# Retention gate tiles as fp32 products in column strips, with half of the decode row folded on VectorE

## The chip, the cores and the metric

One Trainium2 chip, all 8 cores, one launch. Each core works on its own 64 prompt tokens and on one decode token, and reads its own copies of the weights from HBM. The cores exchange nothing. The metric is the device time of the slowest core in microseconds: the median of the runs before is 366.3 us (3 runs, 366.16 to 366.45).

Engine names as in the rows: PE is TensorE, PEld its weight loads, DVE is VectorE, ACT is ScalarE, POOL is GpSimd, SP is SyncE, which issues the weight DMAs.

## The reference, cut to what matters

```python
rq, rk, rv, rg, qa, ckv, kr, gr, gm = split_cols(rms_norm(h) @ w_in)     # one projection, nine parts
o_ret, s_new = retention_chunk(rq, rk, rv, s_prev, log_gamma)            # retention branch
o_mla = mla_decode(q, c, kr, cache_ckv, cache_krope, page_table)         # latent attention; decode reads 32 cache pages
r = (silu(rg) * rms_norm(o_ret)) @ w_ret_o                               # rg: the retention gate, 1024 channels
m = o_mla @ w_mla_o
h = h + (sigmoid(gr) * r + sigmoid(gm) * m) @ w_out
h = h + relu(rms_norm(h) @ w_up)**2 @ w_down
```

The change touches only how `rg` and `silu(rg)` are computed. All data are fp32. `x` enters a product without its row norm: the factor `r` of the row (1/rms) is put on the result, so silu of a gate value z is `(z*r) * sigmoid(z*r)`.

## The kernel before, in words

**Weights.** All weights come as tiles of 128 partitions by 2048 (1 MB). `STREAM` lists them in the order of use; `FIRST` (also `G`) gives the first tile of a kind. The retention gate is tiles `rg` 0 to 3: tiles 0 and 1 give channels 0 to 511 (each holds four blocks of 128 rows of the contraction), tiles 2 and 3 channels 512 to 1023. After them come `gr` (4) and `gm` (4), the gates of the two branches. `Ring` assigns each tile a buffer (`slot`), and SP issues a tile's DMA as soon as the tile that was in that buffer is used (`ring.used`, and `ring.folded` where VectorE uses it too).

**Two ways to multiply by a weight tile.** Tiles before `Ring.SPLIT` are split: ScalarE rounds the tile to fp32r (`split_hi`, L223), VectorE takes the rest (`split_lo`, L228), and the helper `tile` on TensorE does three fp32r products per block (L500 to L502; 12 of 512 columns for a tile), for all 66 own rows at once (64 prompt tokens, the decode token, one spare). Tiles from `SPLIT` on are multiplied in plain fp32: the helper `strips` (L515) puts the 64 prompt tokens on two strips of 64 columns of the array, one for each half of the tile's 512 channels. The decode token is then a row of its own. A block of it goes either to TensorE on four strips of 32 columns (`new_row`, L524; `on_pe` says how many of a tile's four blocks), or to VectorE, which adds weight times scalar into a `fold` buffer (`fold`, L1555 and L1558); a few small products over the 128 partitions of the fold buffer (`sums` L544, `add_folded` L531) finish that row.

**The loop around the gates.** `WORK` is a list written once and walked by PE, ACT and DVE in the same order. It interleaves the 12 gate tiles (`gate` 0 to 11: `rg`, `gr`, `gm`) with the 32 cache pages of the decode attention: gates 0, 1, 2, 3, 4 stand before pages 0, 2, 5, 7, 10, gate 5 before page 13. Every engine works its queue in order.

- A `page` on PE is 12 products of 260 columns (L487 to L489) into one of two bank pairs, then the transposes of the page three places further on (`turn_page`, L742). ACT squares a page's keys (`k_squares`, L1272), copies its scores (`page_s_nope`) and rounds the page to come (`page_t_hi`); DVE sums the squares (`page_ssq`, L1620) and takes the rounding rest (`page_t_lo`, L1562).
- All gates are summed in the same PSUM bank, `bank(4)`. So the first tile of a pair of tiles waits until the result of the pair before has been read: `gate(2)` and `gate(4)` wait for `silu_done` 1 and 2, which DVE sets after its `silu` instruction (L1582) in gates 1 and 3. From `gate(6)` on the wait is for ACT's sigmoid alone (`sig_done`).
- ACT's sigmoid of a pair of `rg` tiles (L1245) stands in gates 1 and 3 (66 by 512); that of `gr` and `gm` (`gate_out`, L1250 and L1251) in the `WORK` entry `sums`, two pages after the second tile of the pair. The first sigmoid needs a load of ScalarE's function table.

**Before the loop** stand the retention results, `results(0)` to `results(3)` on PE (L703 to L708), which ACT copies out (`o_tok`), with `new_state(h)` on PE (L717) and DVE (L1538). Among them ACT and DVE split the tiles to come, `rv` and then `rg` 0 to 2; `rg` 3 is split within the loop, at `turn` 0. `page` 1 also waits until DVE has set `sn_ready` 4, after `new_state(3)`, and `own_x`, the fp32 copy of the own tokens, is loaded after the DMA of `rg` tile 2 and scaled by DVE in gate 2.

Of the kernel before, what the change touches and what calls it, by code (L numbers as in the profile page):

```python
# [231 lines left out]
def program(nc, inputs, outputs):  # L232
# [821 lines left out]
    def scalar(act):  # L1054
# [185 lines left out]
        def gate(n):  # L1240
            g = G["rg"] + n
            if n in (1, 3):
                c = n // 2
                act.wait_ge(ring.used, g + 1)
# [114 lines left out]
    def vector(dve):  # L1359
# [207 lines left out]
        def gate(n):  # L1567
            g = G["rg"] + n
            if n == 0:
# [8 lines left out]
            if n % 2 and n < 4:
                c = n // 2
                gated = silu[:, c * 512:(c + 1) * 512]  # L1580
                dve.wait_ge(sig_done, c + 1)
# [6 lines left out]
            if n == 2:  # L1588
                dve.wait_ge(tables_in, 48)
                V.tensor_tensor(own_x[:], own_x[:], wide(const("gmix"), OWN), ALU.mult).then_inc(own_set, 1)  # L1590
            if n >= 4:
# [501 lines left out]
```

## Time and profile before

| | us |
|---|---|
| median of 3 runs | 366.3 |
| the profiled execution | 367.15 |
| its span, core 7, the slowest | 365.4 |
| spans of cores 0 to 7 | 362.7, 363.9, 364.0, 361.5, 364.4, 364.7, 363.2, 365.4 |
| mean granted TensorE clock, core 7 | 1.000 |

| core 7 | busy us | share |
|---|---|---|
| PE | 345.1 | 94% |
| DVE | 267.1 | 73% |
| ACT | 137.4 | 38% |
| POOL | 39.0 | 11% |

The span runs from a core's first to its last instruction; the time of an execution has 1.75 us around it (367.15 - 365.4). In the span, the loop of gates and cache pages stands from about 129 to 218 us, the rest of the attention and the branch products from there to 270, the MLP to the end. In the chain of work that ended last, PE has 74% and DVE 15%.

### The profile page before, as it was taken

Reading aid. Unit: us, or ns where it says so; the run is one execution under the profiler, and the core shown is the slowest. Engines: PE = TensorE matmul, PEld = TensorE weight load, DVE = VectorE, ACT = ScalarE, POOL = GpSimd, SP = SyncE. Lnnn points to the kernel's source line nnn. Section 1 sums busy time; section 2 is a strip of 40 time slices with the busy share of each in tenths; the row PEclk is TensorE's granted clock in tenths of the full one; section 3 lists DMA queues with packets and bytes.
Section 4 is the critical chain, followed back from the end, with each engine's and each line's share of the span. In section 5 each row is a group of like instructions: output and inputs, shape, how many; then the busy total and the mean of one; then the engine's idle time right before and its main releaser. Section 6 shows DMA issues by size and latency. Waiting matters only on the chain.

```text
span 365.4 us, 7578 instructions; the slowest of 8 cores (361.5 to 365.4 us)
## 1 busy us (share of the span) xinstructions
PE 345.1 (94%) x3068; PEld 261.7 (72%) x3068; DVE 267.1 (73%) x480; ACT 137.4 (38%) x313; POOL 39.0 (11%) x54
## 2 busy tenths in 40 slices
PE   0699999999999989999999999999999999999996
PEld 0599996458889868798788888566766655555553
DVE  2760699998886477699788898657212899999965
ACT  0858539575246679344334432030110111111100
POOL 0001319523005060000000000000000000000000
PEclk9999999999999999999999999999999999999999
DMA  7999738329007999789544429379677999999901
GB/s 156 341 336 353 272 116 241 119 69 315 37 2 231 310 296 333 232 289 333 189 154 138 145 74 314 139 235 309 228 268 226 351 332 337 346 341 342 351 32 29
DMA packets 15347, 84.59 MB, mean 232 GB/s; under 512 B 3118, under 2 KB 3792, under 8 KB 7120
## 3 DMA queue, kind: packets, MB, share of 16 engines
q1 hardware_dynamic: 14160, 79.39, 65.3%
q0 software_dynamic: 1152, 4.72, 3.9%
q8 instruction: 24, 0.39, 0.4%
q14 instruction: 11, 0.09, 0.1%
HBM read 83.15 MB, written 0.95 MB: 230 GB/s over the span
## 4 chain that ended last, share of the span: by engine, by line
PE 74%; DVE 15%; ACT 4%; issue 3%; DMA 2%; DVEq 0%; SPq 0%; ACTq 0%
PE pair L515 25%; PE pair L524 6%; PE pair L487 4%; PE pair L488 4%; PE pair L489 4%; PE pair L855 3%; DVE ring_lo L228 3%; PE pair L665 2%; PE pair L835 2%; DMA x_raw<-in_x_t 2%; DVE ret_keys_sin L1422 2%; PE pair L554 2%; PE pair L742 2%; PE pair L555 2%; PE pair L556 2%
## 5 line engine op out<-in xcount | busy, mean ns | idle before, releaser
L228 DVE TENSOR_TENSOR ring_lo<-ring_raw,ring_hi 128x2048 fp32r<-128x2048 f32 (+3 forms) x18 | 34.8, 1937 | 13.2 <-ACT ring_hi L223 13.2
L487 PE MATMUL pair<-wq_hi,page_t_hi 128*128 128x260 f32 x128 | 38.6, 301 | 0.3 <-issue 0.3
L488 PE MATMUL pair<-wq_hi,page_t_lo 128*128 128x260 f32 x128 | 36.2, 283 | 0.0
L489 PE MATMUL pair<-wq_lo,page_t_hi 128*128 128x260 f32 x128 | 36.2, 283 | 0.0
L1272 ACT ACTIVATE k_squares<-pair 128x512 f32<-128x512 f32 x32 | 19.2, 599 | 40.8 <-PE pair L489 39.1
L223 ACT ACTIVATE ring_hi<-ring_raw 128x2048 fp32r<-128x2048 f32 (+3 forms) x18 | 28.7, 1598 | 10.2 <-PE pair L574 5.3
L487 PEld LDWEIGHTS pair<-wq_hi,page_t_hi 128*128 128x128 f32 x128 | 24.1, 189 | 3.9 <-issue 2.1
L1620 DVE TENSOR_REDUCE page_ssq<-k_squares 128x8 f32<-128x512 f32 x32 | 21.7, 680 | 6.9 <-ACT k_squares L1272 6.9
L1558 DVE SCALAR_TENSOR_TENSOR fold<-ring_raw,padded,fold 128x512 f32<-128x512 f32 x30 | 22.5, 751 | 5.2 <-ACT padded L1336 3.8
L554 PE MATMUL pair<-ring_hi,x_hi 128*128 128x288 f32 (+1 forms) x40 | 12.9, 322 | 12.7 <-DVE ring_lo L228 12.7
L488 PEld LDWEIGHTS pair<-wq_hi,page_t_lo 128*128 128x128 f32 x128 | 24.1, 189 | 0.1
L489 PEld LDWEIGHTS pair<-wq_lo,page_t_hi 128*128 128x128 f32 x128 | 24.1, 188 | 0.0
L1558 DVE SCALAR_TENSOR_TENSOR fold<-ring_late,padded,fold 128x512 f32<-128x512 f32 x25 | 18.8, 752 | 1.5
L1320 ACT ACTIVATE u_t<-pair 128x256 f32<-128x256 f32 x8 | 3.1, 384 | 42.2 <-PE pair L980 42.2
L573 PE MATMUL pair<-x_lo,ring_hi 128*128 128x266 f32 (+1 forms) x64 | 18.3, 285 | 0.0
L572 PE MATMUL pair<-x_hi,ring_hi 128*128 128x266 f32 (+1 forms) x64 | 18.2, 285 | 0.0
L574 PE MATMUL pair<-x_hi,ring_lo 128*128 128x266 f32 (+1 forms) x64 | 18.2, 285 | 0.0
L554 PEld LDWEIGHTS pair<-ring_hi,x_hi 128*128 128x128 f32 (+1 forms) x40 | 7.7, 192 | 12.9 <-DVE x_lo L1376 12.6
L665 PE MATMUL pair<-ret_weights_hi,x_tok_hi 128*128 128x328 f32 (+1 forms) x40 | 14.3, 359 | 0.1
L1558 DVE SCALAR_TENSOR_TENSOR fold<-ring_raw,own_x,fold 128x512 f32<-128x512 f32 x18 | 13.6, 756 | 0.5
L1562 DVE TENSOR_TENSOR page_t_lo<-pair,page_t_hi 128x256 fp32r<-128x256 f32 x32 | 13.2, 414 | 0.9 <-ACT page_t_hi L1055 0.9
L500 PE MATMUL pair<-ring_hi,own_x_hi 128*66 128x512 f32 (+1 forms) x32 | 12.5, 390 | 0.6 <-DVE ring_early_lo L228 0.6
(393 smaller groups left out, 871.5 us busy)
## 6 DMA issues: line engine op xcount, KB each, us to landing
ring_raw<-in_w_up SPq DMA_DIRECT2D x6, 1024.0 KB, 10.4
ring_late<-in_w_down SPq DMA_DIRECT2D x5, 1024.0 KB, 17.7
ring_raw<-in_w_down SPq DMA_DIRECT2D x5, 1024.0 KB, 19.3
ring_raw<-in_w_rv SPq DMA_DIRECT2D x4, 1024.0 KB, 6.8
ring_raw<-in_w_rg SPq DMA_DIRECT2D x4, 1024.0 KB, 7.8
ring_raw<-in_w_gr SPq DMA_DIRECT2D x4, 1024.0 KB, 9.7
ring_late<-in_w_up SPq DMA_DIRECT2D x4, 1024.0 KB, 8.6
ring_mid<-in_w_gm SPq DMA_DIRECT2D x3, 1024.0 KB, 14.4
```

The costliest lines, as they stand in the source:

```text
L223: self.nc.scalar.activation(self.high[g % self.HI][:, cols], self.raw_of(g)[:, cols], ACT.Copy).then_inc(self.hi_done, 1)
L228: self.nc.vector.tensor_tensor(self.low_of(g)[:, cols], self.raw_of(g)[:, cols], self.high[g % self.HI][:, cols].bitcast(F32), ALU.subtrac ...
L487: mm(out, xh, wh, start=(n == 0), stop=False, skip_group_check=True)
L488: mm(out, xl, wh, start=False, stop=False, skip_group_check=True)
L489: last = mm(out, xh, wl, start=False, stop=(n == len(pairs_of) - 1), skip_group_check=True)
L515: end = mm(out[NEW * h:NEW * h + NEW, :], x(k), w[:, k, 256 * h:256 * h + 256], start=(first and k == 0), stop=(last and k == 3), skip_gro ...
L524: end = mm(out[32 * c:32 * c + 32, :], x(k), w[:, k, P * c:P * c + P], start=(first and k == 0), stop=(last and k == n - 1), skip_group_ch ...
L554: mm(out, xh, ring.hi(g)[:, k % 4, :], start=(k == 0), stop=False, skip_group_check=True)
L665: mm(out, xh, a_hi[0:n, t, :], start=(t == 0), stop=False, skip_group_check=True)
L1272: nc.scalar.activation(k2[n % 2][:].rearrange("p (f h) d -> p f (h d)", f=2), pairs[n % 2][:, :, 0:HH * ND], ACT.Square).then_inc(k_sq, 1)
L1558: V.scalar_tensor_tensor(acc[:], w[:, k, :], x(k), acc[:], ALU.mult, ALU.add).then_inc(ring.folded, 1)
L1620: V.tensor_reduce(ssq[:, n, :], k2[n % 2][:], AX.X, ALU.add).then_inc(k_red, 1)
```

## The change

- `rg` tiles are no longer split: `SPLIT` moves from `FIRST["gr"]` to `FIRST["rg"]`. So the ring's rounding buffers become weight buffers four tiles earlier, and `gr` 0 to 2 are fetched once the last `rv` tile is used.
- On PE a gate of `rg` is `strips` for the prompt tokens and, for two of the four blocks (`RG_ON_PE`), 8 products of 128 columns on four strips of 32 (L763); the other two blocks are folded by DVE.
- `sums` entries for gates 1 and 3 come into `WORK` (after pages 3 and 8): PE adds the folded half (`gate_row`, L770), ACT takes the sigmoid of the prompt part and of the row (two instructions, L1258 and L1259), DVE multiplies in six instructions (`gate_in`, L1603 and L1606) and then sets `silu_done`. The sigmoid and `silu` of gates 1 and 3 go.
- `own_x` is fetched four tiles earlier and scaled ahead of the loop. ACT's copies of `kr_t` and `qr_t` into the stacks, and `ident_r` and `mask_r`, move to `results(0)`.

```diff
-    MLP_ON_PE, LAST_ON_PE, EARLY = 1, 2, 6
-    SPLIT = FIRST["gr"]
+    MLP_ON_PE, LAST_ON_PE, RG_ON_PE, EARLY = 1, 2, 2, 6
+    SPLIT = FIRST["rg"]
...
-            if n % 2 and n > 4 and page == (NPG - 1 if n == 11 else CUT[n] + 1):
+            if n % 2 and page == (NPG - 1 if n == 11 else CUT[n] + 1):
                 WORK.append(("sums", n // 2))
...
+            pe.wait_ge(own_set, 3)
+            done = strips(G["rg"] + n, bank(4)[:, 0:256], lambda k: own_x[:, 4 * half + k, 0:NEW], half == 0, half == 1)
             if c < 2:
-                tile(G["rg"] + n, bank(4)[0:OWN, :], *own(4 * half), half == 0, half == 1)
-            else:
-                pe.wait_ge(own_set, 3)
-                strips(G["rg"] + n, bank(4)[:, 0:256], lambda k: own_x[:, 4 * half + k, 0:NEW], half == 0, half == 1).then_inc(ring.used, 1)
+                w = ring.whole(G["rg"] + n)
+                for k in range(ring.RG_ON_PE):
+                    for i in range(4):
+                        done = mm(bank(4)[32 * i:32 * i + 32, 256:256 + P], own_x[:].rearrange("p k i -> p (k i)")[:, (4 * half + k) * OWN + NEW:(4 * half + k) * OWN + NEW + 32], w[:, k, P * i:P * i + P], start=False, stop=False, skip_group_check=True)
+            done.then_inc(ring.used, 1)
+
+        def gate_row(c):
+
+            pe.wait_ge(ring.folded, ring.folds(G["rg"] + 2 * c + 1))
+            for i in range(4):
+                last = mm(bank(4)[32 * i:32 * i + 32, 256:256 + P], ones[:, 0:32], acc_a[c % 2][:, P * i:P * i + P], start=False, stop=True, skip_group_check=True)
+            last.then_inc(dsum, 1)
...
-            if h < RH - 1:
-                S(G["rv"] + h + 3)
+            if h == 0:
+                S(G["rv"] + 3)
...
-            if h == 1:
                 copy(kr_stack[part(1), :], kr_t[:]).then_inc(part_hi, 1)
                 copy(qr_stack[part(2), :, :], qr_t[:]).then_inc(part_hi, 1)
+                copy(ident_r[:], ident)
+                copy(mask_r[:].rearrange("p t i -> p (t i)"), const("mask"))
...
-                nc.scalar.activation(silu[:, c * 512:(c + 1) * 512], bank(4)[0:OWN, :], ACT.Sigmoid, scale=r_tok[0:OWN, 0:1]).then_inc(sig_done, 1)
...
+            if c < 2:
+                wait(act, silu_done, c)
+                nc.scalar.activation(sig[:, 3, :], bank(4)[:, 0:256], ACT.Sigmoid, scale=r_strip[:, 0:1]).then_inc(sig_done, 1)
+                nc.scalar.activation(sig[:, 2, 0:P], bank(4)[:, 256:256 + P], ACT.Sigmoid, scale=r_strip[:, 1:2]).then_inc(sig_done, 1)
+                return
...
-        S(G["rv"] + RH + 2)
...
-                if n == 0:
-                    S(G["rg"] + 3)
...
-        L(14)
+        dve.wait_ge(tables_in, 48)
+        V.tensor_tensor(own_x[:], own_x[:], wide(const("gmix"), OWN), ALU.mult).then_inc(own_set, 1)
...
-        L(15)
...
-                L(16)
...
-                V.scalar_tensor_tensor(gated, bank(4)[0:OWN, :], r_tok[0:OWN, 0:1], gated, ALU.mult, ALU.mult).then_inc(silu_done, 1)
...
+            fold(g, acc_a[c % 2], lambda k: own_x[:, 4 * half + k, NEW:NEW + 1], half == 0, SUMS["gate"] + c - 1)
...
+        def gate_in(c):
+
+            dve.wait_ge(sig_done, 2 * c + 2)
+            for h in range(2):
+                strip = slice(NEW * h, NEW * h + NEW)
+                V.scalar_tensor_tensor(silu[0:NEW, 512 * c + 256 * h:512 * c + 256 * h + 256], bank(4)[strip, 0:256], r_strip[strip, 0:1], sig[strip, 3, :], ALU.mult, ALU.mult)
+            for i in range(4):
+                row = slice(32 * i, 32 * i + 2)
+                last = V.scalar_tensor_tensor(silu[NEW:OWN, 512 * c + P * i:512 * c + P * i + P], bank(4)[row, 256:256 + P], r_strip[row, 1:2], sig[row, 2, 0:P], ALU.mult, ALU.mult)
+            last.then_inc(silu_done, 1)
...
-            elif what == "turn":
-                if n == 0:
-                    L(G["rg"] + 3)
+            elif what == "sums" and n < 2:
+                gate_in(n)
...
-            if g == G["rg"] + 2:
+            if g == G["rv"] + RH - 1:
```

ACT ahead of the loop, before: from the split of `rg` tile 1 (`ring_hi_128`; L1055 is ACT's copy) to the second and third cache page (`page_t_hi_178`, `page_t_hi_179`).

```order
L223 ACTIVATE ring_hi_128<-ring_raw_124 128x2048
L1055 ACTIVATE o_tok<-pair 66x256
L1222 ACTIVATE o_junk,o_squares<-o_tok 66x256
L1055 ACTIVATE page_t_hi_177<-pair 128x256
L1055 ACTIVATE ident_r<-consts 128x128
L1055 ACTIVATE mask_r<-consts 128x330
L223 ACTIVATE ring_hi_129<-ring_raw_126 128x2048
L1055 ACTIVATE page_t_hi_178<-pair 128x256
L1055 ACTIVATE page_t_hi_179<-pair 128x256
```

The same place after (L1067 is the copy there): the splits are gone, and `ident_r` and `mask_r` stand ahead of `o_tok` of the second result.

```order
L1067 ACTIVATE ident_r<-consts 128x128
L1067 ACTIVATE mask_r<-consts 128x330
L1067 ACTIVATE o_tok<-pair 66x256
L1234 ACTIVATE o_junk,o_squares<-o_tok 66x256
...
L1067 ACTIVATE page_t_hi_177<-pair 128x256
L1067 ACTIVATE page_t_hi_178<-pair 128x256
L1067 ACTIVATE page_t_hi_179<-pair 128x256
```

DVE in the loop, before: from page 1 on, with the `silu` of gate 1 ahead of page 2, and the split of `rg` tile 3.

```order
L1620 TENSOR_REDUCE page_ssq<-k_squares_173 128x8
L1562 TENSOR_TENSOR page_t_lo_181<-pair,page_t_hi_177 128x256
L1582 SCALAR_TENSOR_TENSOR silu<-pair,x_and_c_rms,silu 66x512
L1620 TENSOR_REDUCE page_ssq<-k_squares_172 128x8
L1562 TENSOR_TENSOR page_t_lo_182<-pair,page_t_hi_178 128x256
L1620 TENSOR_REDUCE page_ssq<-k_squares_173 128x8
L1562 TENSOR_TENSOR page_t_lo_183<-pair,page_t_hi_179 128x256
L228 TENSOR_TENSOR ring_lo_121<-ring_raw_120,ring_hi_130 128x2048
```

DVE at the same pages, after: gate 1 is two folds, and the six `silu` pieces stand behind pages 2 and 3, ahead of page 4.

```order
L1563 SCALAR_TENSOR_TENSOR fold_190<-ring_raw_124,own_x,fold_190 128x512 x2
L1626 TENSOR_REDUCE page_ssq<-k_squares_172 128x8
L1567 TENSOR_TENSOR page_t_lo_182<-pair,page_t_hi_178 128x256
L1626 TENSOR_REDUCE page_ssq<-k_squares_173 128x8
L1567 TENSOR_TENSOR page_t_lo_183<-pair,page_t_hi_179 128x256
L1603 SCALAR_TENSOR_TENSOR silu<-pair,r_strip,sig 64x256 x2
L1606 SCALAR_TENSOR_TENSOR silu<-pair,r_strip,sig 2x128 x4
L1626 TENSOR_REDUCE page_ssq<-k_squares_172 128x8
```

What DVE does for `silu_done` has moved from the place behind gate 1 to one page ahead of gate 2, which waits for it.

ACT at the first of the new `sums` entries, after: behind the work for page 3 (`page_t_hi_179` is page 6, rounded ahead) and ahead of page 4.

```order
L1279 ACTIVATE k_squares_173<-pair 128x512
L1067 ACTIVATE page_s_nope<-pair 128x8
L1067 ACTIVATE page_t_hi_179<-pair 128x256
L1258 ACT_TABLE_LOAD
L1258 ACTIVATE sig<-pair,r_strip 128x256
L1259 ACTIVATE sig<-pair,r_strip 128x128
L1067 ACTIVATE page_krope_t<-pair 128x128
```

The table load and the sigmoid have moved here from their place behind page 1.

## Rows read from the trace of the kernel before

**Rows 1.** Busy time in 160 to 213 us: PE, PEld, DVE, ACT, POOL; clock; DMA.

```profile
160.00:213.00 53.00, 53.00 (x443) 45.61 (x440) 45.73 (x96) 21.00 (x71) 1.99 (x5) 1.00 0.59 203
```

**Rows 2.** Timeline, PE, start of the loop: start, length, instruction [idle before <-releaser].

```profile
128.19 0.70 PE L717 MATMUL pair<-o_tok,k_new_tok 66*128 66x256 f32 x2 [0.45 <-ACT o_tok L1055]
...
132.16 0.38 PE L742 MATMUL pair<-consts,page_group_x 128*128 128x128 f32 x2
133.21 0.44 PE L742 MATMUL pair<-consts,page_group_x 128*128 128x128 f32 x2 [0.66 <-DVE page_t_lo L1562]
...
134.93 0.44 PE L742 MATMUL pair<-consts,page_group_x 128*128 128x128 f32 x2
135.69 0.36 PE L487 MATMUL pair<-wq_hi,page_t_hi 128*128 128x260 f32 x1 [0.33 <-issue]
```

**Rows 3.** Timeline, ACT and DVE ahead of page 0.

```profile
124.48 1.92 ACT L223 ACTIVATE ring_hi<-ring_raw 128x2048 fp32r<-128x2048 f32 x1 [3.08 <-DMA ring_raw<-in_w_rg]
...
130.52 2.29 DVE L228 TENSOR_TENSOR ring_lo<-ring_raw,ring_hi 128x2048 fp32r<-128x2048 f32 x1 [1.34 <-ACT ring_hi L223]
...
133.98 0.64 ACT L1055 ACTIVATE page_t_hi<-pair 128x256 fp32r<-128x256 f32 x2
```

**Rows 4.** Timeline, PE: gate 2 and its next page; gate 4; gate 5 with neighbours.

```profile
145.19 0.47 PE L500 MATMUL pair<-ring_hi,own_x_hi 128*66 128x512 f32 x1
...
148.04 0.28 PE L487 MATMUL pair<-wq_hi,page_t_hi 128*128 128x260 f32 x1
...
159.67 1.95 PE L515 MATMUL pair<-ring_raw,own_x 128*64 128x256 f32 x16
...
166.52 0.38 PE L742 MATMUL pair<-consts,page_group_y 128*128 128x128 f32 x2
...
166.83 1.95 PE L515 MATMUL pair<-ring_raw,own_x 128*64 128x256 f32 x16
...
168.71 0.39 PE L487 MATMUL pair<-wq_hi,page_t_hi 128*128 128x260 f32 x1
```

**Rows 5.** Timeline, PE: decode row on four strips (four blocks); a fold's end.

```profile
229.21 1.06 PE L524 MATMUL pair<-ring_raw,ret_t 128*32 128x128 f32 x32
...
289.45 0.43 PE L531 MATMUL pair<-fold,ones_padded 128*32 128x128 f32 x8
289.69 0.40 PE L524 MATMUL pair<-ring_raw,padded 128*32 128x128 f32 x8
```

**Rows 6.** Timeline, ACT: table load; squares of pages 3, 8 and 14; sigmoids.

```profile
140.16 1.28 ACT L1245 ACT_TABLE_LOAD   x1
141.46 0.69 ACT L1245 ACTIVATE silu<-pair,x_and_c_rms 66x512 f32<-66x512 f32 x1
...
143.48 0.60 ACT L1272 ACTIVATE k_squares<-pair 128x512 f32<-128x512 f32 x1 [0.52 <-PE pair L489]
...
157.75 0.60 ACT L1272 ACTIVATE k_squares<-pair 128x512 f32<-128x512 f32 x1 [0.66 <-PE pair L489]
...
172.33 0.60 ACT L1272 ACTIVATE k_squares<-pair 128x512 f32<-128x512 f32 x1 [0.93 <-PE pair L489]
...
173.34 0.48 ACT L1250 ACTIVATE sig<-pair,r_strip 128x256 f32<-128x256 f32 x1
173.71 0.26 ACT L1251 ACTIVATE sig_new<-pair,r_strip 128x4 f32<-128x4 f32 x1
```

**Rows 7.** Timeline, DVE: instructions of the shapes nearest to the six pieces.

```profile
164.36 0.47 DVE L1601 SCALAR_TENSOR_TENSOR o_tok<-o_tok,o_rms,silu 66x256 f32<-66x256 f32 x1
164.75 0.68 DVE L1620 TENSOR_REDUCE page_ssq<-k_squares 128x8 f32<-128x512 f32 x1
...
229.67 1.21 DVE L1652 TENSOR_TENSOR scores_t<-pair,k_rms 18x132 f32<-18x132 f32 x4
...
281.79 0.48 DVE L1764 TENSOR_TENSOR h_row<-pair,x_row 128x128 f32<-128x128 f32 x2
```

**Rows 8.** Timeline, PE of core 5, the instruction of rows 2's first row.

```profile
127.44 0.70 PE L717 MATMUL pair<-o_tok,k_new_tok 66*128 66x256 f32 x2
```

More of the change, by code:

```diff
@@ L170, in __init__ @@
         self.count = [self.slot[:g + 1].count(s) for g, s in enumerate(self.slot)]
-        self.on_pe = [0 if g < FIRST["branch"] else 4 if g < FIRST["mlp"] else self.MLP_ON_PE if g < len(STREAM) - 1 else self.LAST_ON_PE for g in range(len(STREAM))]
+        self.on_pe = [0 if g < FIRST["rg"] else self.RG_ON_PE if g < FIRST["gr"] else 0 if g < FIRST["branch"] else 4 if g < FIRST["mlp"] else self.MLP_ON_PE if g < len(STREAM) - 1 else self.LAST_ON_PE for g in range(len(STREAM))]
     def shaped(self, tensor, g):
@@ L439, in program @@
     part = lambda i: slice(RD * i, RD * i + RD)
-    SUMS = {"gate": 0, "branch": 5, "h": 6, "down": 6 + 2 * (FF // 512)}
-    ADDED, PICKED = (lambda i: 7 + 2 * i), (lambda i: 8 + 2 * i)
+    SUMS = {"gate": 0, "branch": 7, "h": 8, "down": 8 + 2 * (FF // 512)}
+    ADDED, PICKED = (lambda i: 9 + 2 * i), (lambda i: 10 + 2 * i)
     STEP = {"ret": 1, "mla": 2, "new": 4}
@@ L802, in tensor @@
                 turn(bank(7)[:, HK:HK + P], page_keys(n), ident).then_inc(krp_turned, 1)
+            elif what == "sums" and n < 2:
+                gate_row(n)
             elif what == "sums":
@@ L889, in tensor @@
                 pe.wait_ge(ret_ready, RH)
-                pe.wait_ge(sig_done, 10)
+                pe.wait_ge(sig_done, 12)
                 pe.wait_ge(ct_lo_done, NPG)
@@ L1238, in page_hi @@
             copy(ct_hi[n % CT_PARTS][:], page_t(n)).then_inc(ct_hi_done, 1)
[L1240 to L1244, printed above, removed]
-                nc.scalar.activation(silu[:, c * 512:(c + 1) * 512], bank(4)[0:OWN, :], ACT.Sigmoid, scale=r_tok[0:OWN, 0:1]).then_inc(sig_done, 1)
         def gate_out(c):
-            act.wait_ge(dsum, SUMS["gate"] + c - 1)
+            act.wait_ge(dsum, SUMS["gate"] + c + 1)
             act.wait_ge(r_more, 7)
+            if c < 2:
[3 more added lines that the diff above has]
+                return
             nc.scalar.activation(sig[:, c - 2, :], bank(4)[:, 0:256], ACT.Sigmoid, scale=r_strip[:, 0:1]).then_inc(sig_done, 1)
@@ L1576, in gate @@
                 V.tensor_tensor(qr_stack[part(1), :, :], qr_t[:], qr_hi[:].bitcast(F32), ALU.subtract).then_inc(qd_done, 1)
-                L(16)
[L1578 to L1581, printed above, removed]
-                V.scalar_tensor_tensor(gated, bank(4)[0:OWN, :], r_tok[0:OWN, 0:1], gated, ALU.mult, ALU.mult).then_inc(silu_done, 1)
             if n == 3:
@@ L1587, in gate @@
                 rsqrt(dve, y_o[0:OWN], t_o[0:OWN], ss_o[0:OWN], chain, N_CHAIN["o"], roots)
[L1588 to L1591, printed above, removed]
-                c, half = divmod(n, 2)
-                dve.wait_ge(own_set, 3)
-                fold(g, acc_a[c % 2], lambda k: own_x[:, 4 * half + k, NEW:NEW + 1], half == 0, SUMS["gate"] + c - 3)
+            c, half = divmod(n, 2)
+            dve.wait_ge(own_set, 3)
+            fold(g, acc_a[c % 2], lambda k: own_x[:, 4 * half + k, NEW:NEW + 1], half == 0, SUMS["gate"] + c - 1)
             if 4 <= n < 4 + RH:
@@ L1622, in vector @@
                     page_lo(n + AHEAD)
-            elif what == "turn":
-                if n == 0:
-                    L(G["rg"] + 3)
+            elif what == "sums" and n < 2:
+                gate_in(n)
             elif what == "rope":
@@ L1735, in vector @@
         dve.wait_ge(ring.used, G["branch"] + 4)
-        dve.wait_ge(sig_done, 10)
+        dve.wait_ge(sig_done, 12)
         V.tensor_tensor(tr[:].rearrange("p n c -> p (n c)"), bank(4)[:, :], sig[:, 0:2, :].rearrange("p n c -> p (n c)"), ALU.mult).then_inc(mix_step, 1)
@@ L1774, in vector @@
                 if what == "up":
-                    fold(g + n, acc_a[i % 2], lambda k: h_p[:, 4 * n + k, LAST:LAST + 1], n == 0, ADDED(i - 2) if i >= 2 else SUMS["gate"] + 3 + i)
+                    fold(g + n, acc_a[i % 2], lambda k: h_p[:, 4 * n + k, LAST:LAST + 1], n == 0, ADDED(i - 2) if i >= 2 else SUMS["gate"] + 5 + i)
                     if i == 1 and n == 0:
```

7 lines of the change are left out of this document (2 added, 5 removed).

## The prediction, made before the changed kernel ran

> **What bounds the kernel now.** I read the spans of the cores first, then the busy time by stretch, then the timelines of PE, ACT and DVE side by side, as an average over the span tells nothing of a change this local. From 160 to 213 us PE is busy 53.00 of 53.00 us at full clock [rows 1]: whatever PE loses or gains before gate 4 arrives at the end of the loop undiminished, as nothing after it waits for anything else. Ahead of that PE is short of work only at the start of the loop, where three waits stand [rows 2]: for ACT's `o_tok`, for DVE's `page_t_lo`, and ahead of page 1. Their causes are the splits of `rg` tiles: ACT stood 3.08 us for the DMA of `rg` tile 0 and then split it, and DVE was at a split of 2.29 us when the first cache page was due [rows 3]. So the change pays at the start of the loop. What it costs is read from gates 2 and 4, where PE waits for `silu_done`.
>
> **The change, part by part.**
>
> *Start of the loop: a gain of 1.85 us.* With no split of `rg` in their queues, ACT and DVE are ahead of PE here. The product at 128.19 loses its wait of 0.45, some 0.55 from start to start. The second transpose starts 1.05 after the first, where 0.2 would do: 0.85. Page 1 starts 0.76 after its transpose; 0.2 would do, and part of the rest stays, since `sn_ready` 4 still comes behind the rounding of pages 1 and 2, which follow PE's transposes: 0.45 [rows 2]. Bounds: 1.3 (the idle times that the rows name, less a bit at page 1) and 2.3. The copies that ACT now does earlier stand in the 3.08 us in which it waited; without that cover they would delay the second `o_tok`, which PE needs only for the third result. `own_x` must be scaled when gate 0 starts; it is fetched four tiles earlier and DVE has no split there, so I cost this at nothing; a late landing would cost its lateness once.
>
> *The gate tiles on PE: nearly nothing.* Before, a gate takes 2.85 us to the next page (145.19 to 148.04). Strips alone take 1.88 (166.83 to 168.71), and the page product behind them is 0.39 long and not 0.28 [rows 4]. The row half on four strips: 1.06 for four blocks, so 0.5 for two [rows 5]. That is 2.5 for a gate, and the strips start 0.31 after the transposes ahead of them [rows 4], which eats a part: I take a gain of 0.15 for each of the four gates, between 0 and 0.35. The two `gate_row` come on top: the like of it took 0.24 to the next start [rows 5]; I take 0.3 each. In sum the products cost as much as before. ACT and DVE lose four splits each; DVE gets eight folds, and has idle time for them.
>
> *Gate 2: PE now waits 2.8 us.* Here the order decides. PE's queue from page 3 on is: `gate_row`, one transpose, page 4, gate 2, which may not write the bank before `silu_done` 1. In the same time ACT and DVE must do a chain that stood three pages ahead before. With the lead of 1.85 + 2 x 0.15 = 2.15:
> - squares of page 3 at 143.48 - 2.15 = 141.33; the place of the sigmoid comes 1.01 later (172.33 to 173.34 in a like `sums` entry), at 142.34;
> - there the table load: 1.30 to the first sigmoid (140.16 to 141.46), 143.64; 0.37 to the second; that has 128 columns, between the 0.26 of 4 columns and the 0.48 of 256, so 0.37: done at 144.38 [rows 6];
> - six pieces on DVE, which stands waiting for them: two of 64 x 256 at 0.39 each (164.36 to 164.75, 66 x 256), four of 2 x 128. No row has two partitions; the nearest shapes are 0.24 (128 x 128) and 0.30 (18 x 132) [rows 7]. In sum 1.75 to 2.0, and no row shows 128 columns for less; I take 1.87. Done at 146.25, and PE starts 0.05 later, at 146.3.
>
> PE would have been ready at 145.19 - 2.15 + 0.3 + 0.17 = 143.5. So it waits 2.8, and gate 2 starts 1.1 late instead of 1.7 early. The page behind it starts at 146.3 + 2.5 = 148.8, 0.8 late; gate 3 brings 0.15, so 0.65 late.
>
> *Gate 4: PE waits again, 1.5 us.* Between `gate_row` (after page 8) and gate 4 stands page 9 alone. Squares of page 8 at 157.75 + 0.65 = 158.4; sigmoids at 159.4 and done at 160.15 (no table load now) [rows 6]; pieces done at 162.0; gate 4 at 162.1 against 159.67 [rows 4]. Late by 2.4 us. From gate 6 on the wait is for ACT's sigmoid alone, as before, and PE is full [rows 1]. DVE has had its pieces by then, and its folds for gate 4 shift by less than PE.
>
> By the trace the table load costs its 1.28 us and the sigmoid follows at once (140.16, 141.46) [rows 6]. The Trainium skill (ScalarE: Activation LUTs, What ACT_TABLE_LOAD costs) puts a switch of function sets at about 1283 ns for the load and about 1380 ns for a drain. By that page gate 2 would wait 1.4 us longer and the result would be 370.1; the load agrees with the row, the drain does not show there.
>
> *Sum.* Core 7: 365.4 + 2.4 = 367.8 us of span. Core 5 does not have the first of the three waits [rows 8], so it gains 0.55 less: 364.7 + 2.95 = 367.65. The slowest core stays at 367.8. The profiled execution (367.15) is 0.85 above the median of the runs; against that median the forecast is 366.3 + 2.4 = **368.7 us**.
>
> **The rivals.**
>
> *Faster: the waits at gates 2 and 4 are covered.* Then PE keeps what it gains: 2.15 - 0.3 + 0.3 - 0.3 = 1.85 us, 364.4. The point from which it decides is gate 2: the chain behind page 3 must be over by 143.5, so take 2.2 us from the squares and not 5.0. For it: ACT has idle time in the loop (21.00 busy of 53 us [rows 1]), so the sigmoid can follow early. Against it: the order puts the chain behind page 3, and the table load and the pieces alone are 3.2.
>
> *No change: the chain is shorter than its neighbours say.* If the table load were over while ACT waits for PE, gate 2 would start 1.3 earlier, the end would be 1.1 late, 367.4; if also the four small pieces took 0.17 each, 0.3 less at either gate, 0.5 late, 366.8. For it: pieces of two partitions may be cheap. Against it: ACT doesn't wait at that place, as the page's work ahead of it ends later than `gate_row`; and all rows of 128 columns agree.
>
> *Slower still.* ACT stops at the table load for twice the row's 1.28 us [rows 6], since here, unlike in the row, work for PE stands right behind it: 368.7 + 1.28 = 370.0. Or DVE bound by the folds: in the loop it gets 8 folds and 12 pieces and loses two splits, two `silu` and the scaling of `own_x`, some 3 us more by the rows, in a stretch where it waits for ACT and PE now; I see no place where PE would wait for it beyond the two named.
>
> *The change doesn't do what it says.* If strips and row half did not run beside each other, a gate would take some 4 us (twice 1.88); the strips of gates 4 and 5 [rows 4] speak against it.
>
> **How the numbers follow.** About 0.2% (0.7 us) is what a measurement of this kernel tells from no change. The forecast 368.7 has 0.73, with its own range 367.5 to 369.9: the start of the loop (1.3 to 2.3) moves the end by +0.5 to -0.5, the gates by 0.3, the pieces, which count twice, by 0.3 to either side. The slower rivals have 0.09, the shorter chain 0.10, of which 0.08 is within 0.2% and the rest above it, the covered wait 0.08. So faster 0.08, same 0.08, slower 0.84. The range that holds it 8 times in 10 leaves out the faster case, the lower part of the shorter chain and what lies beyond the longer stop: 366.9 to 370.0.
>
> **What the profile after would show.** Step 1: no wait above 0.3 us on PE ahead of gate 1, and the second pair of transposes at about 131.7 and not 133.21. Step 2: from `gate` strips to the next page about 2.5 us. Step 3: at gate 2, a wait of L515 of 2 to 3 us, released by DVE's `silu` pieces, with ACT's table load in the chain ahead of it; page 5 some 0.8 later than before. Step 4: a wait of about 1.5 us at gate 4. Step 5: the same shift from gate 4 to the end of the loop and of the kernel. It is wrong if L515 of gates 2 and 4 starts right behind its transposes, or if a gain in the start of the loop beyond 4 us pays for both waits.

## The result, and the profile after

The changed kernel takes 372.07 us (median of 5), the kernel before in the same comparison 366.45: ratio 1.0149, 95% interval 1.0133 to 1.0165. One of the five took 424.5 us, with cores 0 to 3 at a mean granted clock of 0.81 to 0.87; the ratio leaves such slow runs out. In a second comparison (run `e12_changed_again`) the ratio is 1.0163 (1.0138 to 1.0188). So it is slower, as forecast, but by 5.6 us and not by 2.4, and 372.07 lies above the range of 366.9 to 370.0. The profiled execution took 372.26 us; its slowest core is core 6 with a span of 370.5 us.

The page of core 6: the engines' busy time, and the line of the granted clock in 40 slices of the span, which on the page of the kernel before reads 9 in every slice.

```profile
PE 346.9 (94%) x3164; PEld 262.1 (71%) x3164; DVE 265.3 (72%) x494; ACT 130.5 (35%) x311; POOL 36.7 (10%) x54
...
PEclk9999999999999998899999999999999999999999
```

The two 8s are new. The forecast was made on core 7, so its timeline after is read: PE, from the product of L725 (a landmark ahead of all that changes) to gate 4 and to the last pages.

```profile
118.38 0.28 PE L725 MATMUL pair<-x_and_c_rms,consts 64*64 64x1 f32 x4
...
130.04 0.60 PE L742 MATMUL pair<-consts,page_group_x 128*128 128x128 f32 x4
130.40 0.37 PE L487 MATMUL pair<-wq_hi,page_t_hi 128*128 128x260 f32 x1
...
132.30 0.44 PE L742 MATMUL pair<-consts,page_group_x 128*128 128x128 f32 x2 [0.22 <-DVE page_t_lo L1567]
133.07 0.36 PE L487 MATMUL pair<-wq_hi,page_t_hi 128*128 128x260 f32 x1 [0.33 <-issue]
...
139.03 0.37 PE L487 MATMUL pair<-wq_hi,page_t_hi 128*128 128x260 f32 x1
...
140.56 0.38 PE L742 MATMUL pair<-consts,page_group_x 128*128 128x128 f32 x2
140.87 0.43 PE L770 MATMUL pair<-fold,consts 128*32 128x128 f32 x8
...
141.31 0.37 PE L487 MATMUL pair<-wq_hi,page_t_hi 128*128 128x260 f32 x1
...
146.27 3.61 PE L515 MATMUL pair<-ring_raw,own_x 128*64 128x256 f32 x16 [3.05 <-DVE silu L1606]
149.81 0.65 PE L763 MATMUL pair<-ring_raw,own_x 128*32 128x128 f32 x16
150.38 0.39 PE L487 MATMUL pair<-wq_hi,page_t_hi 128*128 128x260 f32 x1
...
154.12 1.95 PE L515 MATMUL pair<-ring_raw,own_x 128*64 128x256 f32 x16
155.99 0.65 PE L763 MATMUL pair<-ring_raw,own_x 128*32 128x128 f32 x16
156.57 0.39 PE L487 MATMUL pair<-wq_hi,page_t_hi 128*128 128x260 f32 x1
...
160.55 0.39 PE L487 MATMUL pair<-wq_hi,page_t_hi 128*128 128x260 f32 x1
...
164.16 1.95 PE L515 MATMUL pair<-ring_mid,own_x 128*64 128x256 f32 x16 [1.54 <-DVE silu L1606]
166.04 0.39 PE L487 MATMUL pair<-wq_hi,page_t_hi 128*128 128x260 f32 x1
...
217.67 0.37 PE L487 MATMUL pair<-wq_hi,page_t_hi 128*128 128x260 f32 x1
```

The same 16 products of L515 take 1.95 us at gates 3 and 4 and 3.61 at gate 2, behind the wait of 3.05. The busy time by stretch of core 7 says why (PE, PEld, DVE, ACT, POOL, then the granted clock, the DMA share and GB/s).

```profile
142.00:144.00 2.00, 1.22 (x11) 0.98 (x9) 0.63 (x3) 1.99 (x5) 0.00 (x0) 1.00 1.06 339
...
146.00:148.00 2.00, 1.73 (x10) 0.99 (x12) 1.90 (x5) 0.00 (x0) 0.00 (x0) 0.60 1.02 324
148.00:150.00 2.00, 2.00 (x18) 0.87 (x18) 0.57 (x1) 0.00 (x0) 0.00 (x0) 0.55 1.03 350
150.00:152.00 2.00, 2.00 (x29) 1.80 (x22) 0.00 (x0) 0.00 (x0) 0.00 (x0) 1.00 0.97 377
```

From the end of the stop to 150 us PE worked mostly at the lower of its two levels (1.2 GHz), then at 2.4 GHz again. What it waited for is the chain that the forecast named. ACT and DVE of core 7:

```profile
140.76 0.60 ACT L1279 ACTIVATE k_squares<-pair 128x512 f32<-128x512 f32 x1 [0.72 <-PE pair L489]
...
141.72 1.28 ACT L1258 ACT_TABLE_LOAD   x1
143.02 0.47 ACT L1258 ACTIVATE sig<-pair,r_strip 128x256 f32<-128x256 f32 x1
143.39 0.36 ACT L1259 ACTIVATE sig<-pair,r_strip 128x128 f32<-128x128 f32 x1
```
```profile
143.78 0.98 DVE L1603 SCALAR_TENSOR_TENSOR silu<-pair,r_strip,sig 64x256 f32<-64x256 f32 x2 [1.37 <-ACT sig L1259]
144.78 1.44 DVE L1606 SCALAR_TENSOR_TENSOR silu<-pair,r_strip,sig 2x128 f32<-2x128 f32 x4
146.25 0.69 DVE L1626 TENSOR_REDUCE page_ssq<-k_squares 128x8 f32<-128x512 f32 x1
```

For the sum, the same places are needed from the kernel before. PE of core 7, starts of pages that [rows 2, 4] do not have:

```profile
119.65 0.28 PE L725 MATMUL pair<-x_and_c_rms,consts 64*64 64x1 f32 x4
...
133.42 0.36 PE L487 MATMUL pair<-wq_hi,page_t_hi 128*128 128x260 f32 x1
...
141.75 0.37 PE L487 MATMUL pair<-wq_hi,page_t_hi 128*128 128x260 f32 x1
143.53 0.37 PE L487 MATMUL pair<-wq_hi,page_t_hi 128*128 128x260 f32 x1
...
154.35 0.28 PE L487 MATMUL pair<-wq_hi,page_t_hi 128*128 128x260 f32 x1
...
157.69 0.37 PE L487 MATMUL pair<-wq_hi,page_t_hi 128*128 128x260 f32 x1
...
161.55 0.39 PE L487 MATMUL pair<-wq_hi,page_t_hi 128*128 128x260 f32 x1
...
213.18 0.37 PE L487 MATMUL pair<-wq_hi,page_t_hi 128*128 128x260 f32 x1
```

The cores reach L725 between 117.1 and 119.7 us before and between 117.4 and 119.9 after; the spread is as wide in the one as in the other, so the stretches are counted from this landmark on (core 7, us):

| from, to | before | after | difference | forecast |
|---|---|---|---|---|
| L725 to page 1 | 16.04 | 14.69 | -1.35 | -1.85 - 0.15 |
| page 1 to page 3 (gate 1) | 6.06 | 5.96 | -0.10 | -0.15 |
| page 3 to page 4 (`gate_row`) | 1.78 | 2.28 | +0.50 | +0.3 |
| page 4 to page 5 (gate 2) | 4.51 | 9.07 | +4.56 | +2.65 |
| page 5 to page 7 (gate 3) | 6.31 | 6.19 | -0.12 | -0.15 |
| page 7 to page 9 (`gate_row`) | 3.34 | 3.98 | +0.64 | +0.3 |
| page 9 to page 10 (gate 4) | 3.86 | 5.49 | +1.63 | +1.5 |
| page 10 to page 30 | 51.63 | 51.63 | 0 | 0 |
| sum | | | +5.76 | +2.4 |

### The profile page after: what moved, and what is told of

The parts are those of the page before. It is cut to its first block, busy times and chain, and to the rows that moved or that the text cites. A ratio compares the mean times of both kernels' runs of the same rounds, so it can differ in the third digit from the quotient of the medians.

```text
span 370.5 us, 7790 instructions; the slowest of 8 cores (368.8 to 370.5 us)
## 1 busy us (share of the span) xinstructions
PE 346.9 (94%) x3164; PEld 262.1 (71%) x3164; DVE 265.3 (72%) x494; ACT 130.5 (35%) x311; POOL 36.7 (10%) x54
## 4 chain that ended last, share of the span: by engine, by line
PE 70%; DVE 14%; DMA 6%; ACT 5%; issue 3%; SPq 2%; DVEq 0%; ACTq 0%
PE pair L515 27%; DMA x_tok<-in_x_tok 6%; PE pair L524 5%; PE pair L487 4%; PE pair L488 3%; PE pair L489 3%; PE pair L867 3%; PE pair L665 2%; PE pair L847 2%; DVE ring_lo L228 2%; DVE ret_keys_sin L1427 2%; PE pair L742 2%; PE pair L667 2%; PE pair L666 2%; ACT square_junk L1089 2%
## 5 line engine op out<-in xcount | busy, mean ns | idle before, releaser
L228 DVE TENSOR_TENSOR ring_lo<-ring_raw,ring_hi 128x2048 fp32r<-128x2048 f32 (+3 forms) x14 | 25.6, 1838 | 7.7 <-ACT ring_hi L223 7.1
L223 ACT ACTIVATE ring_hi<-ring_raw 128x2048 fp32r<-128x2048 f32 (+3 forms) x14 | 21.1, 1511 | 8.4 <-PE pair L574 4.7
L515 PE MATMUL pair<-ring_raw,own_x 128*64 128x256 f32 x128 | 17.3, 417 | 3.0 <-DVE silu L1606 3.0
L1563 DVE SCALAR_TENSOR_TENSOR fold<-ring_mid,padded,fold 128x512 f32<-128x512 f32 x22 | 16.5, 751 | 4.8 <-ACT padded L1341 3.8
L1563 DVE SCALAR_TENSOR_TENSOR fold<-ring_raw,padded,fold 128x512 f32<-128x512 f32 x22 | 16.5, 751 | 1.1
L1563 DVE SCALAR_TENSOR_TENSOR fold<-ring_raw,own_x,fold 128x512 f32<-128x512 f32 x20 | 15.1, 756 | 0.6
```

What stands on the lines that cost most here:

```text
L223: self.nc.scalar.activation(self.high[g % self.HI][:, cols], self.raw_of(g)[:, cols], ACT.Copy).then_inc(self.hi_done, 1)
L228: self.nc.vector.tensor_tensor(self.low_of(g)[:, cols], self.raw_of(g)[:, cols], self.high[g % self.HI][:, cols].bitcast(F32), ALU.subtrac ...
L515: end = mm(out[NEW * h:NEW * h + NEW, :], x(k), w[:, k, 256 * h:256 * h + 256], start=(first and k == 0), stop=(last and k == 3), skip_gro ...
L1563: V.scalar_tensor_tensor(acc[:], w[:, k, :], x(k), acc[:], ALU.mult, ALU.add).then_inc(ring.folded, 1)
```

## The experiments

The theory after the first reading: the loss is PE's two waits and the lower clock behind the first; without them the change would pay. The rival: strips, row half, folds and pieces are slower beside the pages and the weight DMAs than what they replace. Ratios are against the kernel before, run on the same chip as each; the last column is the time in us from L725 to the end of PE's last product, median of cores 4 to 7, on which every profiled run but e3 ends last.

| run | ratio (95%) | wait at gate 2, 4 | cores with the lower clock behind it | L725 to end |
|---|---|---|---|---|
| before | | 0, 0 | 0 of 8 | 241.9 |
| changed | 1.0149 (1.0133 to 1.0165) | 3.05, 1.54 | 8 | 247.9 |
| e12 changed again | 1.0163 (1.0138 to 1.0188) | 3.05, 1.54 | 6 | 247.1 |
| e1 table early | 1.0099 (1.0078 to 1.0119) | 1.62, 1.54 | 0 | 245.6 |
| e2 filler | 1.0105 (1.0088 to 1.0122) | 0.45, 1.54 | 0 | 246.2 |
| e3 order alone | 1.0116 (1.0096 to 1.0136) | 1.82, 0.37 | 4 | 245.0 |
| e4 a page more | 1.0065 (1.0048 to 1.0082) | 1.25, 1.46 | 0 | 244.4 |
| e5 both | 1.0041 (1.0025 to 1.0058) | 0, 0 | 0 | 243.5 |
| e6 row folded | 1.0120 (1.0103 to 1.0137) | 0, 0 | 3, behind `gate_row` | 245.6 |
| e7 one block | 1.0035 (1.0019 to 1.0051) | 0, 0 | 0 | 243.2 |
| e9 copies back | 1.0170 (1.0153 to 1.0187) | 3.05, 1.54 | 8 | 249.0 |
| e10 table in idle time | 0.9986 (0.9972 to 1.0000) | 0, 0 | 0 | 241.4 |
| e11 and one block | 0.9975 (0.9960 to 0.9989) | 0, 0 | 0 | 241.0 |

**Is it the stop that lowers the clock?** Three runs.

In `e1_table_early` ScalarE gets one more instruction, behind its copy of `mask_r`:

```diff
+                nc.scalar.activation(sig[:, 3, 0:2], ident[:, 0:2], ACT.Sigmoid)
```

> The changed kernel with one more instruction: a sigmoid of two columns on ScalarE among its copies in results(0), so that the function table is loaded ahead of the loop. Gate 2's wait becomes 3.05 - 1.28 = 1.8 us. Theory (the wait is long enough for the granted clock to fall, and what it costs behind the wait is 2.8 us on core 6; the 1.54 us at gate 4 left the clock at full): the strips of gate 2 take 1.95 and not 3.68, the kernel gains 1.3 + 2.8 = 4.1 us: about 368.0. Rival (the strips at gate 2 are slow because of what runs beside them, folds on DVE and weight DMAs): they stay at about 3.6, the gain is 1.3: about 370.8.

In `e2_filler` TensorE gets products ahead of the wait of gate 2:

```diff
+                    if c == 1:
+                        pe.wait_ge(k_free, 4)
+                    for _ in range(6 if c == 1 else 0):
+                        mm(pairs[1][:, 0, 0:256], ident, own_x[:].rearrange("p k i -> p (k i)")[:, 0:256], start=True, stop=True, skip_group_check=True)
                     pe.wait_ge(silu_done, c)
```

> The changed kernel with six fp32 products of 256 columns, whose result nobody reads, on PE ahead of gate 2's wait (some 2.6 us of work in the 3.05 us). The wait itself and its releaser stay. Theory (the clock falls because PE stands): gate 2 starts at the same time, its strips take 1.95, and the kernel gains 2.2 to 2.8 us: about 369.5. Rival (contention with DVE and DMA, or the weights of gate 2 late): strips still take 3.6, about 372.1.

In `e3_order_alone`, the kernel before has its sigmoid (ScalarE) and `silu` (VectorE) of gates 1 and 3 in the `sums` entries 0 and 1, where TensorE does nothing:

```diff
-            if n % 2 and n > 4 and page == (NPG - 1 if n == 11 else CUT[n] + 1):
+            if n % 2 and page == (NPG - 1 if n == 11 else CUT[n] + 1):
...
+            elif what == "sums" and n < 2:
+                gate(2 * n + 1)
...
+            elif what == "sums" and n < 2:
+                gated = silu[:, n * 512:(n + 1) * 512]
+                dve.wait_ge(sig_done, n + 1)
+                V.scalar_tensor_tensor(gated, bank(4)[0:OWN, :], r_tok[0:OWN, 0:1], gated, ALU.mult, ALU.mult).then_inc(silu_done, 1)
```

> The kernel before with one part of the change alone: sigmoid and silu of gates 1 and 3 stand where the change puts them, behind pages 3 and 8; rg tiles are still split and multiplied as before. Theory (the order of the work for silu_done makes the loss): PE waits at gate 2 for table load, sigmoid 0.69 and silu 0.75, until about 147.3 and not 145.2, so 2.1 us, and 0.6 at gate 4: 366.4 + 2.7 = 369.1, and up to 2.5 more if the clock falls behind a wait of 2.1. Rival (the loss is of the strips, the row half and the six pieces): nothing changes, 366.4.

PE of core 7 with the filler, around gate 2:

```profile
144.63 2.76 PE L757 MATMUL pair<-own_x,consts 128*128 128x256 f32 x12
147.84 1.95 PE L515 MATMUL pair<-ring_raw,own_x 128*64 128x256 f32 x16 [0.45 <-DVE silu L1610]
```

The strips wait for the same instruction of DVE, among the same folds and weight DMAs, and take 1.95 on all eight cores. So contention falls, and PE's standing still is the cause. (The time is 370.9 and not 369.5. By the ratios the gain is 1.6 to 2.1 us, by the last column 1.7, for the 2.2 to 2.8 expected: from gate 2 to gate 3 the changed kernel loses 1.5 to 1.7 us to the clock on seven cores, and 2.8 on core 6 alone.) In the run with the early table load the strips take 1.95 too, on all cores, behind a wait of 1.62. That run came out at 370.9 and not 368.0. The load stands in front of `o_tok` and PE waits for that (0.44 at L717), so page 0 is 12.7 us behind L725 instead of 12.0; and the 2.8 us that the expectation took for the clock were core 6's.

The kernel before with the order alone shows the clock best: every core waits 1.82 us, and four of them (0, 3, 5, 7) fall to the lower level, four do not. PE, core 1 and then core 5:

```profile
145.88 0.45 PE L500 MATMUL pair<-ring_hi,own_x_hi 128*66 128x512 f32 x1 [1.82 <-DVE silu L1630]
...
147.31 0.40 PE L500 MATMUL pair<-ring_hi,own_x_hi 128*66 128x512 f32 x1
...
148.72 0.28 PE L487 MATMUL pair<-wq_hi,page_t_hi 128*128 128x260 f32 x1
```
```profile
145.43 0.44 PE L500 MATMUL pair<-ring_hi,own_x_hi 128*66 128x512 f32 x1 [1.82 <-DVE silu L1630]
...
147.75 0.63 PE L500 MATMUL pair<-ring_hi,own_x_hi 128*66 128x512 f32 x1
...
149.82 0.28 PE L487 MATMUL pair<-wq_hi,page_t_hi 128*128 128x260 f32 x1
```

The gate takes 2.84 us on core 1 and 4.39 on core 5: the clock alone costs 1.55. And moving `silu` behind page 3, without any strip, makes the kernel before slower by 1.2%: the order alone, with the clock that falls behind its wait, makes a loss of most of that size. That the order decides is as forecast.

In the changed kernel itself, run again, two cores of eight (5 and 7) kept the clock behind the same stop: from gate 2 to gate 3 they take 6.2 us and the other six 7.7 to 7.9. PE of core 4 and of core 7:

> The changed kernel itself, on the chip of these runs. Both theories: ratio 1.013 to 1.017, stop of 3.05 at gate 2 with the clock below full behind it on most cores, stop of 1.54 at gate 4 with the clock at full behind it on all.

```profile
147.90 3.63 PE L515 MATMUL pair<-ring_raw,own_x 128*64 128x256 f32 x16 [3.05 <-DVE silu L1606]
```
```profile
147.12 1.95 PE L515 MATMUL pair<-ring_raw,own_x 128*64 128x256 f32 x16 [3.05 <-DVE silu L1606]
```

**Are the waits the whole loss?** The gates that wait are moved away from the chain, then the table load as well.

```diff
-    CUT = (0, 2, 5, 7, 10, 13, 16, 18, 21, 23, 26, 29, NPG)
+    CUT = (0, 2, 6, 8, 11, 13, 16, 18, 21, 23, 26, 29, NPG)
```

> The changed kernel with gates 2, 3 and 4 one page later (before pages 6, 8 and 11), so that two pages and not one stand between gate_row and the gate that waits. The table load stays where it is. Theory: the wait at gate 2 becomes 3.05 - 1.66 - 0.2 = 1.2 us and leaves the clock at full, that at gate 4 (1.54) goes: gain 1.9 + 2.8 + 1.5 = 6.2, about 365.9, level with the kernel before. Rival (strips slow from contention): gain 3.4, about 368.7.

`e5_both` has the sigmoid of `e1_table_early` and:

```diff
-    CUT = (0, 2, 5, 7, 10, 13, 16, 18, 21, 23, 26, 29, NPG)
+    CUT = (0, 2, 6, 8, 12, 14, 16, 18, 21, 23, 26, 29, NPG)
```

> The changed kernel with the table loaded ahead of the loop and gates 2, 3 one page later, 4 and 5 two and one pages later (before pages 6, 8, 12 and 14), so that two pages stand between either gate_row and the gate that waits. (In the run with one page more, gates 3 and 4 moved together, so that gate 4 still had one page ahead of it and its wait of 1.46 stayed.) Theory (the two waits and the clock behind the first are the whole loss): wait at gate 2 1.25 - 1.28 = 0, at gate 4 1.46 - 1.66 = 0; what is left is the start of the loop (-1.4 to -1.7), two gate_row (+0.5 each) and four gates (-0.1 each): 0.8 to 1.1 us faster than the kernel before, ratio 0.997 to 0.998. Rival (strips, row half and folds cost more than the work they replace, the waits only hid it: DVE late with page_t_lo and page_ssq): 1 us or more slower than before, ratio over 1.003, with PE waiting for DVE elsewhere.

`e6_row_folded` adds this to it (`e7_one_block` with 1 in place of 0):

```diff
-    MLP_ON_PE, LAST_ON_PE, RG_ON_PE, EARLY = 1, 2, 2, 6
+    MLP_ON_PE, LAST_ON_PE, RG_ON_PE, EARLY = 1, 2, 0, 6
```

> As the run with both, and the row of the rg tiles is folded on DVE whole (RG_ON_PE 0): 8 products of 32 x 128 less on PE for each gate (0.58 us each in the trace, 2.3 us in all), 8 folds of 0.75 us more on DVE. Theory (PE is the bound and DVE has room once the waits are covered): 2 us faster than the run with both, ratio 0.992. Rival (DVE becomes the bound in the first pages, as four folds of one gate, 3.0 us, stand ahead of a page's page_t_lo, which PE's transposes need): PE waits for page_t_lo or fold at gates 0 and 1, the gain is eaten: ratio 0.996 to 1.002.

> Between these two: one block of the four on PE (RG_ON_PE 1), three folded. Theory: half the gain, ratio 0.995. Rival (DVE bound): ratio 0.996 to 1.000 with a wait of PE for DVE of about 0.5 us at gate 0 or 1.

With a page more the wait at gate 2 is 1.25, as expected, and the strips take 1.95 on all cores; by the last column that is worth 3.5 us, the 1.8 of the wait and the clock. The time, 369.1, is nearer to the rival's figure (368.7), but because the wait at gate 4 stayed (1.46), as the edit moved gate 3 along, and because the clock was counted at core 6's 2.8.

With both repairs the two waits are gone, but the kernel is still 0.4% slower than before: the ratio is the rival's, and so is one wait for DVE. Yet the strips are at 1.95 everywhere. PE of core 7 in e5 has three new waits:

```profile
123.57 0.70 PE L717 MATMUL pair<-o_tok,k_new_tok 66*128 66x256 f32 x2 [0.43 <-ACT o_tok L1067]
...
163.04 0.30 PE L812 MATMUL pair<-consts,page_group_x 128*128 128x128 f32 x1 [0.65 <-DVE page_s_raw L1620]
175.77 1.95 PE L515 MATMUL pair<-ring_mid,own_x 128*64 128x256 f32 x16 [0.55 <-ACT sig_new L1263]
```

The first is e1's, 0.68 by the starts of page 0. The second comes from moving gate 3: its six pieces follow it by a page, and DVE now does them straight ahead of its step for the page keys (`page_s_raw`). The third comes from moving gate 5: its sigmoids now stand right ahead of gate 6. (With gates 3 and 5 back at their places, e10 below has neither.) Together they are 1.9 us, and without them e5 would have 241.6 in the last column, about the 241.9 of before.

Folding the whole row turns the bound around. PE of core 6 in e6 waits for DVE at `gate_row`, and DVE does four folds in a row ahead of that (the second line is DVE):

```profile
143.92 0.43 PE L770 MATMUL pair<-fold,consts 128*32 128x128 f32 x8 [1.83 <-DVE fold L1564]
```
```profile
140.76 3.11 DVE L1564 SCALAR_TENSOR_TENSOR fold<-ring_raw,own_x,fold 128x512 f32<-128x512 f32 x4
```

The rival of that run holds in that DVE is the bound, but the loss is beyond its range (1.012 for 0.996 to 1.002), and PE waits at both `gate_row` (1.8 and 1.1 to 1.5 us), not at gates 0 and 1. With one block on PE (e7) the time misses both figures, which were counted from a better e5; against e5 as measured it is 0.3 us shorter by the last column and level in the comparison.

**ScalarE's copies back at their old place.**

```diff
+            if h == 1:
                 copy(kr_stack[part(1), :], kr_t[:]).then_inc(part_hi, 1)
                 copy(qr_stack[part(2), :, :], qr_t[:]).then_inc(part_hi, 1)
-                copy(ident_r[:], ident)
-                copy(mask_r[:].rearrange("p t i -> p (t i)"), const("mask"))
...
         page_hi(0)
+        copy(ident_r[:], ident)
+        copy(mask_r[:].rearrange("p t i -> p (t i)"), const("mask"))
```

> The changed kernel with ScalarE's four copies back at their old places (kr_t and qr_t into the stacks behind o_tok of the second result, ident_r and mask_r behind the first page_t_hi). Theory (this part is neutral: ScalarE stood idle at either place): the loop starts at the same time, page 0 12.0 us after the duplicated scale (L725), as in the changed kernel, and the time is the same within 0.3%, ratio 1.013 to 1.017. Rival (the forward copies are what lets o_tok and page_t_hi be early): page 0 0.5 to 2 us later, ratio 1.017 to 1.021.

Page 0 comes 12.0 us behind L725 on all cores, as in the changed kernel: this part is neutral. The ratio, 1.0170, lies at the edge between the two figures; its interval overlaps both of the changed kernel's. Three cores (5, 6, 7) lost 2.7 to 2.8 us to the clock here, in the changed kernel one.

**A version without the waits.** The table is loaded where ScalarE waits anyway, and only gates 2 and 4 move:

```diff
-    CUT = (0, 2, 5, 7, 10, 13, 16, 18, 21, 23, 26, 29, NPG)
+    CUT = (0, 2, 6, 7, 11, 13, 16, 18, 21, 23, 26, 29, NPG)
...
         page_hi(0)
+        nc.scalar.activation(sig[:, 3, 0:2], ident[:, 0:2], ACT.Sigmoid)
```

`e11_idle_one_block` has `RG_ON_PE` 1 as well.

> The changed kernel with two repairs and no more: the sigmoid that loads the table stands behind the first page_t_hi, where ScalarE waits 2.6 to 3.7 us (in the run with both it stood ahead of o_tok of the second result and cost PE a wait of 0.4, page 0 0.7 late), and gates 2 and 4 stand one page later (before pages 6 and 11), all gates from 5 on at their places, so that the waits of 0.65 (page_s_raw) and 0.55 (sig_new) of the run with both go. Theory (the loss is those waits and nothing else): start of the loop -1.4 on cores 4 to 7, gate_row +1.0, gates -0.4, no wait at gates 2 and 4: 0.7 us under the kernel before, ratio 0.997 to 0.999. Rival (any place of the six pieces on DVE makes something else late): a wait of 0.5 to 1 us on PE for DVE between pages 6 and 13, ratio 1.000 to 1.003.

> As the run with the table loaded in ScalarE's idle time, with one block of the row on PE and three folded (RG_ON_PE 1). Theory: 0.3 to 0.5 us less than that run, as in the pair of runs before (368.35 against 368.60), ratio 0.996 to 0.998. Rival (four more folds, 3.0 us, bind DVE where the pieces moved to): a wait for DVE on PE that takes it back, ratio 0.999 to 1.003.

ACT and then PE of core 4, e10: the load between two pieces of work that wait for PE, and gates 2 and 4 with no wait.

```profile
129.29 1.28 ACT L1265 ACT_TABLE_LOAD   x1
130.58 0.20 ACT L1265 ACTIVATE sig<-consts 128x2 f32<-128x2 f32 x1
132.66 0.66 ACT L1067 ACTIVATE page_t_hi<-pair 128x256 fp32r<-128x256 f32 x2 [1.88 <-PE pair L742]
```
```profile
146.28 1.95 PE L515 MATMUL pair<-ring_raw,own_x 128*64 128x256 f32 x16
...
160.75 1.95 PE L515 MATMUL pair<-ring_mid,own_x 128*64 128x256 f32 x16
```

366.30 and 366.05 us against 366.91: both ratios lie where the theory expected them. With the waits covered the change costs nothing any more. e10 cannot be told apart from the kernel before (its interval ends at 1.0000); e11 is 0.25% faster than the kernel before (its interval ends at 0.9989).

## Why the prediction was right in direction and wrong in size

**Step 3 failed, in one term.** "The page behind it starts at 146.3 + 2.5 = 148.8" priced the gate behind the wait at the full clock: the sum has no term for what the stop does to the clock. From the first strip of gate 2 to page 5 it took 4.11 us on core 7 (146.27 to 150.38) where gate 3 takes 2.45 (154.12 to 156.57): 1.66 more. On core 6 the lower clock reached into page 5 and cost 2.8, and that core ended last. The filler run shows that the stop is the cause. With 1.5 to 2.8 us for it, the forecast would have been 370.2 to 371.5. The trace of before had no stop of this length in the loop, so none of the rows showed this, and no rival named it. But it had one at the end of the kernel: after PE's last product the granted clock fell to the lower level on all eight cores, 2.0 to 4.7 us behind it, and the prediction did not read that. The Trainium skill (TensorE: Matmul & The Clock Gate, What's actually happening) states that the array's default is 1.2 GHz, and that activity releases it to 2.4. The granted clock of 0.55 and 0.60 behind the stop agrees.

The wait itself was 3.05 for 2.8. That it came so near is partly luck, as two misses worked against each other: from the squares of page 3 to gate 2 the chain took 5.51 us (140.76 to 146.27) for 4.97, and PE had work of its own for 2.46 us of them (5.51 - 3.05) and not for 2.17.

**Step 1 was too large.** The waits for `o_tok` and for the second pair of transposes went (L742 x4 at 130.04 waits for nothing). So page 0 comes 12.02 behind L725, for 13.77. But page 1 comes 2.67 behind page 0, later than before (2.27), with a wait of 0.33 still ahead of it, and with gate 0 the start gained 1.35 and not 2.0. That is core 7: to page 1 the gain is 1.7 to 1.8 on cores 0 and 1, 0.7 to 0.9 on cores 2 and 3, which had no wait for `page_t_lo` before, and 0.9 to 1.1 on cores 4 to 6 (e5 and e10 expected 1.4 or more there). From page 0 to page 1 it takes 1.80 on cores 0 to 3 and 2.45 to 2.90 on cores 4 to 7. ACT's `page_t_hi` starts there up to 1.3 us after the transposes, with no other work of its own in between. Why only on that die was not tried and stays open.

**Step 2 was too small.** The two `gate_row` cost 0.50 and 0.64 and not 0.3 each: the first starts 0.31 behind the transposes ahead of it (140.56 to 140.87), a gap that the forecast took into account for strips alone. The gates with a row half gain 0.1 each, not 0.15.

**Step 4 held**: wait 1.54 (1.5 forecast), and the clock stayed full behind it on all cores.

**Step 5 held**: from page 10 to page 30 it is 51.63 before and after, and the shift behind gate 4, 5.76 from L725, is that of PE's last product.

In the chain of step 3 the six pieces took 2.47 us (143.78 to 146.25) for 1.87: 0.49 for each of the two large, 0.36 for each of the four that have two partitions. So the hope of the rival "no change", cheap pieces of two partitions, is refuted. The table load cost its 1.28, with the sigmoid 1.30 after its start (141.72 to 143.02). The drain that the Trainium skill names (ScalarE: Activation LUTs, What ACT_TABLE_LOAD costs), by which the result would have been 370.1, does not show there; the measurement decides.

In sum (core 7): +1.66 clock, +0.65 start, +0.5 `gate_row` (0.2 and 0.3), +0.25 and +0.1 waits, some 0.1 of gates: 3.3, which is the distance between 2.4 and 5.76. Half of it is the clock.

The rival "faster", 1.9 us under the kernel before, needed the waits covered. e10 and e11 (this with one block more on VectorE) do that and are 0.6 and 0.9 under it, so its size was wrong too: the smaller gain at the start and the two `gate_row` take most of the rest.

## What to carry to other kernels

When a step that frees a buffer moves closer to the instruction that needs it, count the distance in pages of work and not in queue places, and price a stop of TensorE of this length (3 us) twice: the stop, and what stands behind it at half the clock. Here stops of up to 1.6 us cost only themselves. The first use of a ScalarE function belongs where ScalarE waits anyway; a table load that is moved into a chain is paid in full. And a repair that moves several gates at once makes new waits; move the fewest, and read the waits again.

## What the runs showed of the hardware that was not expected

- A stop of PE of 3.05 us lowered the clock on 22 of 24 cores (the changed kernel twice, and e9), one of 1.82 (e3) on 4 of 8, one of 1.83 (e6, at `gate_row`) on 3 of 8, waits of 1.62, 1.54 and 1.25 on none. Behind the stop of 3.05 it cost 1.5 to 1.7 us on most of these cores and 2.7 to 2.8 on four. Cores with the same wait to 0.01 us differ, so the time of a kernel that ends with its slowest core takes the worse case.
- Four instructions of DVE on 2 x 128 elements take 0.36 us each, 1.44 in a row, against 0.49 for 64 x 256.
- ACT follows PE's transposes later on one die (0.42 us on core 0, 130.26 to 130.68; 1.30 on core 7, 130.04 to 131.34), in the changed kernel; page 1 is late on cores 4 to 7 in all its variants (2.45 to 3.02 behind page 0, for 1.80), and the cause stays open.
